# All six feed-forwards of a two-block network by seven products of halves

### Which function is being tuned?

```python
def rmsnorm(x, gain=None):
    y = xf * lax.rsqrt(jnp.mean(xf * xf, axis=-1, keepdims=True) + EPS)
    ...

def swiglu(h, wg, wu, wd):
    return (jax.nn.silu(h @ wg) * (h @ wu)) @ wd
...
def swiglu_2(h, w_gate, w_up, w_down):
    return (jax.nn.silu(h @ w_gate) * (h @ w_up)) @ w_down
```

### What does the change do?

The seven-product form is used in the later groups of all six feed-forwards. For the five with 512 tokens the products have 256 columns: 84 for a panel. In the second block, x is multiplied by weight and root in fp32 during the first group's `up` (`ve_scaled`), its token sums are formed there and its halves split anew during the first `down`, so the later groups need no root at evacuation. Panels of the seven-product stages use slots 0 and 1 of the split weights; `op` turns the numbering of their eighths by four where the panel before the stage had slot 1. In the loop of VectorE, the lower right quarter (`lower_right`, C22) is formed at the end of its own pass and not at the start of the next. ff1 keeps its normalised x as ff0 does.

A condensed diff (the many places where an index q of SH, SL or SE becomes op(up, q) are shown by three):

```diff
 GROUPS = {f"{s}{l}": [8, 8, 6] for s in ("ff", "a", "b") for l in range(2)} | {"ff0": [4, 6, 6, 6]}
-SEVEN = {f"ff0.up{g}" for g in (1, 2, 3)}
+SEVEN = {f"ff0.up{g}" for g in (1, 2, 3)} | {f"{name}.up{g}" for name in ("ff1", "a0", "b0", "a1", "b1") for g in (1, 2)}
 PANEL = NC * 2 * P
 EPS = 1e-6
 MOD = 6 * NC
@@ -75,6 +75,8 @@
 
 def slot_of(n):
 
+    if n >= FOUR and n in SEVENS:
+        return SEVENS[n][1] % 2
     if n < FOUR or FIRST["in0"] + 4 <= n < FIRST["out0"]:
         return n % 2
     return (n - FIRST["in0"]) % 4 if n < FIRST["out0"] else (n - FIRST["out0"]) % 4
...
@@ -114,10 +116,10 @@
     at, n, wide = {}, 1, wide_starts()
     for i in range(N_PANELS):
         at[i] = []
-        if i + 1 in SEVENS or i in SEVENS:
+        if i in SEVENS:
             n = i + 2
             continue
...
+           "ff1": seven_buffers("ff1", first, SEQ, ("HH", "HL", "XH", "XL"), base + 219 * 1024 - 256 - 4 * 4 * PANEL)}
     shelf = Shelf(first)
     YS = [shelf.take(f"YS{s}", [P, SEQ]) for s in range(2)]
     second = shelf.at
     tile = 4 * NC * SEQ
+    def seven_places(name, b, shelf):
+
+        half, ks = SEQ // 2, (slice(0, NC // 2), slice(NC // 2, NC))
+        tokens = (slice(0, half), slice(half, SEQ))
+
+        def part(what, dt, at):
+            return nc.alloc_sbuf_tensor_at(f"{what}_{name}", [P, NC // 2, half], dt, offset=at)[:]
+
+        more = {"G": [b["GA"][:], RS[:, 0:SEQ]], "TH": {}, "TL": {}, "TE": {}}
+        more["F"] = nc.alloc_sbuf_tensor_at(f"F_{name}", [P, 4, NC // 2, half], F32, offset=second)
+        tail = nc.alloc_sbuf_tensor_at(f"XR_{name}", [P, NC, TOK], F32R, offset=base)
+        more["TH"]["t1"], more["TL"]["t1"] = tail[:, ks[0], SEQ:TOK], tail[:, ks[1], SEQ:TOK]
+        more["TE"]["t1"] = X[:, ks[1], SEQ:TOK]
+        size = 16 * half
+        t2_high = shelf.at
+        shelf.at += size
+        for t, high, low in (("t2", t2_high, first), ("t3", stats, stats + size)):
+            more["TH"][t], more["TL"][t] = part(f"{t}H", F32R, high), part(f"{t}L", F32R, low)
+            more["TE"][t] = part(f"{t}E", F32, low)
+        more["U"] = shelf.take(f"U_{name}", [P, SEQ])
+        more["s0"] = shelf.take(f"s0_{name}", [P, half])[:]
+        more["s2"], more["s1"] = SS[:, SEQ:TOK], [RS[:, SEQ:TOK], M[:, 2:4, :].rearrange("p j n -> p (j n)")]
+        XE = nc.alloc_sbuf_tensor_at(f"XE_{name}", [P, NC, SEQ], F32, offset=second + 3 * tile)
...
 
 
 
+        def op(up, q):
+
+            return q if slot_of(FIRST[up] - 1) == 0 else (q + 4) % 8
...
-            ac.wait_ge(*V[(name, "t2" if t == "t1" else t, "sum")])
+            if t[0] == "B":
+                ac.wait_ge(*B[(f"{name}.up0", 2 * GROUPS[name][0] - 1)])
+                ac.wait_ge(*V[(name, "F", NC - 1)])
+            else:
+                ac.wait_ge(*V[(name, "t2" if t == "t1" else t, "sum")])
             A.up(ac.activation(b["TH"][t], b["TE"][t], ACT.Copy), (name, t, "H"))
...
                     for r, (w, x) in enumerate(((SH, "TH"), (SH, "TL"), (SL, "TH"))):
-                        mm = te.matmul(PS[:, banks[f](i), 0:half], w[:, q, k * P:(k + 1) * P], b[x][t][:, k, :],
+                        mm = te.matmul(PS[:, banks[f](i), 0:half], w[:, op(up, q), k * P:(k + 1) * P], b[x][t][:, k, :],
                                        start=first and k == 0 and r == 0, stop=k == NC // 2 - 1 and r == 2,
                                        skip_group_check=not first)
                 B.up(mm, (up, f, i))
...
-            V.up(ve.tensor_tensor(SE[:, 7, :], quarter(n, 3), quarter(n, 2), ALU.add), (up, "a1", i))
+            V.up(ve.tensor_tensor(SE[:, op(up, 7), :], quarter(n, 3), quarter(n, 2), ALU.add), (up, "a1", i))
             ve.wait_ge(*V[(up, "a1", i)])
             V.up(ve.tensor_tensor(quarter(n, 3), quarter(n, 3), quarter(n, 0), ALU.add), (up, "a3", i))
 
         def ve_seven_ahead(up, i):
...
             ve.wait_ge(*A[(up, "A1 high", i)])
-            V.up(ve.tensor_tensor(SL[:, 4:6, :].rearrange("p q n -> p (q n)"), quarter(n, 0, 2),
-                                  SH[:, 4:6, :].rearrange("p q n -> p (q n)").bitcast(F32), ALU.subtract),
+            V.up(ve.tensor_tensor(SL[:, op(up, 4):op(up, 4) + 2, :].rearrange("p q n -> p (q n)"), quarter(n, 0, 2),
+                                  SH[:, op(up, 4):op(up, 4) + 2, :].rearrange("p q n -> p (q n)").bitcast(F32), ALU.subtract),
                  (up, "A1 low", i))
 
...
             for i in range(n):
-                if i:
-                    lower_right(i - 1)
-                V.up(low("a1", 1, SE[:, 7, :], i), (up, "a1 low", i))
+                V.up(low("a1", 1, SE[:, op(up, 7), :], i), (up, "a1 low", i))
                 V.up(low("a3", 0, quarter(p0 + i, 3), i), (up, "a3 low", i))
                 ve.wait_ge(*B[(up, "P2", i)])
                 ve.wait_ge(*A[(up, "s0", i)])
@@ -2597,9 +2632,9 @@
                 L.up(low("a4", 3, quarter(p0 + i, 1), i), p0 + i)
                 if i:
                     hidden_low(i - 1)
+                lower_right(i)
                 if i + 1 < n:
                     ve_seven_a2(up, i + 1)
-            lower_right(n - 1)
             ve_split(p0 + n)
             lower_left(n - 1)
             hidden(n - 1)
...
         def ve_halve(g):
             V.up(ve.tensor_scalar(col("post", g * NC, NC), col("post", g * NC, NC), 0.5, None, ALU.mult))
 
+        def ve_scaled(name, b, c, g3):
+
+            half = SEQ // 2
+            V.up(ve.scalar_tensor_tensor(b["F"][:, 2 * (c // 4):2 * (c // 4) + 2, c % 4, :],
+                                         X[:, c, 0:SEQ].rearrange("p (h n) -> p h n", h=2), col("pre", g3 * NC + c),
+                                         RN[:].rearrange("p (h n) -> p h n", h=2), ALU.mult, ALU.mult), (name, "F", c))
+
+        def ve_token_sum2(name, b, t):
+            F, E = b["F"], b["TE"]
+            ve.wait_ge(*V[(name, "F", NC - 1) if t in ("t1", "t3") else (name, {"t2": "t3", "t4": "t2"}[t], "sum")])
+            a, c, op = {"t1": (F[:, 0], F[:, 1], ALU.subtract), "t3": (F[:, 1], F[:, 3], ALU.subtract),
+                        "t2": (E["t3"], F[:, 0], ALU.subtract), "t4": (E["t2"], F[:, 2], ALU.add)}[t]
+            V.up(ve.tensor_tensor(E[t], a, c, op), (name, t, "sum"))
+
         def te_ffn2(name, before):
...
                 else:
-                    te_gemm(up, nk, NC, b["XH"], b["XL"], False, lambda k: None, evac_up)
+                    te_seven(up, nk, b, SEQ // 2)
                 ready = lambda k: te.wait_ge(*V[(up, "HL", k)])
                 if g < len(GROUPS[name]) - 1:
                     te_gemm(down, 4, nk, b["HH"], b["HL"], False, ready, evac_down)
...
 
-                ac_gemm(up, nk, evac_up)
+                def beside_down(p, j):
+                    later = f"{name}.up{g + 1}"
+                    if j == 0 and g == 0 and p < 3:
+                        for t in (("B11", "B21", "B22"), ("t1", "t3"), ("t2",))[p]:
+                            ac_tokens(name, b, t)
+                    if j == 0 and p == 3:
+                        ac_seven_ahead(later, 0)
+                        ac_seven_a2(later, 0)
+
+                if g:
+                    ac_seven(up, nk, b, SEQ // 2, SEQ)
+                else:
+                    ac_gemm(up, nk, evac_up)
                 if g < len(GROUPS[name]) - 1:
-                    ac_gemm(down, 4, lambda m, j: None)
+                    ac_gemm(down, 4, lambda m, j: None, beside_down)
 
         def ve_ffn2(name, g3):
             b, Y, gate = ffn[name], ffn[name]["Y"], gates_of(name)
...
                         V.up(ve.tensor_tensor(Y[:, m, :], PS[:, j, :], Y[:, m, :], ALU.add), (down, "x", m))
-                ve_gemm(up, nk, evac_up)
+                def beside_up(p, j):
+                    if j == 1 and p >= 4:
+                        for c in ((0, 1, 2), (3, 4, 5), (6, 7), ())[p - 4]:
+                            ve_scaled(name, b, c, g3)
+                        for t in ((), (), ("t1",), ("t3",))[p - 4]:
+                            ve_token_sum2(name, b, t)
+
+                def beside_down(p, j):
+                    later = f"{name}.up{g + 1}"
+                    if j == 0 and g == 0 and p < 3:
+                        for t in (("B11", "B21", "B22"), ("t1", "t3"), ("t2",))[p]:
+                            ve_tokens(name, b, t)
+                            if t == "B22":
+                                ve_token_sum2(name, b, "t2")
+                                ve_token_sum2(name, b, "t4")
+                    if j == 0 and p == 3:
+                        ve_seven_sums(later, 0)
+                        ve_seven_ahead(later, 0)
+                        ve_seven_more(later, 0)
+                        ve_seven_a2(later, 0)
+
+                if g:
+                    ve_seven(up, nk, b, SEQ // 2, SEQ)
+                else:
+                    ve_gemm(up, nk, evac_up, beside_up)
                 if g < len(GROUPS[name]) - 1:
-                    ve_gemm(down, 4, evac_down)
```

(62 more changed lines are left out.)

### Where does the old version spend its time?

One profiled execution on the slowest core, in us unless ns is written; L12 is line 12 of the kernel. 1 busy time (PEld: TensorE's weight loads), 2 busy tenths in 40 slices (PEclk: granted clock), 3 DMA queues, 4 the chain that ended last, 5 costly groups with the idle time before them and its releaser, 6 DMA issues.

```text
span 3770.3 us, 50137 instructions
## 1 busy us (share of the span) xinstructions
PE 3638.5 (97%) x21134; PEld 3060.6 (81%) x21134; DVE 1973.1 (52%) x2798; ACT 1269.8 (34%) x1795; POOL 160.3 (4%) x129
## 2 busy tenths in 40 slices
PE   7999999999999889999999999899999999999998
PEld 5876788999978568888888897598888888888887
DVE  4125766755671476433554467674447444566345
ACT  3114434433441344322432233442234223334222
POOL 0001210000000111000000002000000000010000
PEclk9999899999999999999999999999999999999999
DMA  6414111222121131222232222023222222222221
GB/s 257 156 63 157 36 36 67 79 79 90 56 91 66 41 103 55 91 101 96 105 112 101 91 100 74 28 101 108 94 97 102 97 96 101 101 79 102 100 101 56
DMA packets 51374, 345.46 MB, mean 92 GB/s; under 512 B 5793, under 2 KB 8001, under 8 KB 12241
## 3 DMA queue, kind: packets, MB, share of 16 engines
q1 hardware_dynamic: 43632, 305.29, 22.6%
q0 software_dynamic: 5216, 34.88, 2.4%
q10 hardware_dynamic: 2304, 2.10, 0.2%
HBM read 340.14 MB, written 2.10 MB: 91 GB/s over the span
## 4 chain that ended last, share of the span: by engine, by line
PE 87%; DVE 6%; ACT 3%; issue 2%; POOL 1%; DMA 1%; SPq 0%; DVEq 0%; ACTq 0%; POOLq 0%
PE PS L539 42%; PE PS L572 20%; PE PS L2403 7%; PE PS L541 4%; PE PS L1322 2%; PE PS L2281 2%; PE PS L1338 1%; DVE nmax_a L1471 1%; PE PS L1377 1%; PE PS L1909 1%; PE PS L1616 1%; DVE WL L516 1%; ACT WH L511 1%; PE PS L881 1%; PE PS L951 1%
## 5 line engine op out<-in xcount | busy, mean ns | idle before, releaser
L516 DVE TENSOR_TENSOR WL<-raw,WH 128x2048 fp32r<-128x2048 f32 x246 | 563.4, 2292 | 294.0 <-ACT WH L511 293.8
L511 ACT ACTIVATE WH<-raw 128x2048 fp32r<-128x2048 f32 x246 | 468.4, 1906 | 477.9 <-PE PS L539 346.6
L539 PE MATMUL PS<-XL_b,WH 128*128 128x512 f32 x448 | 174.3, 389 | 0.0
L539 PE MATMUL PS<-XH_b,WL 128*128 128x512 f32 x448 | 174.3, 389 | 0.0
L539 PE MATMUL PS<-XL_a,WH 128*128 128x512 f32 x448 | 174.3, 389 | 0.0
L539 PE MATMUL PS<-XH_b,WH 128*128 128x512 f32 x448 | 174.3, 389 | 0.0
L539 PE MATMUL PS<-XH_a,WL 128*128 128x512 f32 x448 | 174.3, 389 | 0.0
L539 PE MATMUL PS<-XH_a,WH 128*128 128x512 f32 x448 | 174.3, 389 | 0.0
L572 PE MATMUL PS<-XHq,WH 128*128 128x512 f32 (+1 forms) x448 | 159.2, 355 | 2.6 <-DVE XLq L2941 2.6
L572 PE MATMUL PS<-XHq,WL 128*128 128x512 f32 (+1 forms) x448 | 154.1, 344 | 0.0
L572 PE MATMUL PS<-XLq,WH 128*128 128x512 f32 (+1 forms) x448 | 153.9, 344 | 0.0
(11 more groups left out here) (532 smaller groups left out, 9350.9 us busy)
## 6 DMA issues: line engine op xcount, KB each, us to landing
raw<-in_panels SPq DMA_DIRECT2D x264, 1024.0 KB, 4.8
ada_win<-in_ada_panels POOLq DMA_DIRECT2D x18, 1024.0 KB, 5.1
ada_at<-in_ada_panels SPq DMA_DIRECT2D x14, 1024.0 KB, 4.8
piece<-in_ada_panels SPq DMA_DIRECT2D x20, 512.0 KB, 6.8
ada_start<-in_ada_panels POOLq DMA_DIRECT2D x6, 1024.0 KB, 18.2
FX<-in_dft_x POOLq DMA_DIRECT2D x2, 2048.0 KB, 8.0
X<-in_xT SPq DMA_DIRECT2D x4, 768.0 KB, 11.1
out<-X ACTq DMA_DIRECT2D x16, 128.0 KB, 1.7
```

Source lines behind the costliest of these rows:

```text
L511: H.up(ac.activation(WH[s].rearrange("p k n -> p (k n)"), raw[:, n % 2, :], ACT.Copy), n)
L516: L.up(ve.tensor_tensor(WL[s].rearrange("p k n -> p (k n)"), raw[:, n % 2, :], WH[s].bitcast(F32).rearrange("p k n -> p (k n)"), ALU.subtr ...
L539: t = te.matmul(PS[:, j, :], lhsT, x[:, k, 0:SEQ], start=st, stop=end)
```

### How long did it take before?

| what | value |
|---|---|
| time, median of 3 runs | 3776.44 us (3775.22 to 3778.19) |
| profiled execution's own time, span | 3771.93 us, 3770.3 us |
| TensorE (PE) busy | 3638.5 us, 97% |
| weight loads (PEld) busy | 3060.6 us, 81% |
| VectorE (DVE) busy | 1973.1 us, 52% |
| ScalarE (ACT) busy | 1269.8 us, 34% |
| chain that ended last | PE 87%, DVE 6%, ACT 3%, issue 2% |
| of it, products L539, L572, L2403 | 42%, 20%, 7% |
| mean granted TensorE clock | 0.981 |
| panel loads | 264 of 1024 KB, median 4.8 us from issue to landing |

### What did the forecast say?

TensorE bounded the kernel, but a load loop would take back most of 59 us. Group edges gave 2.5 us a feed-forward, less 0.5 us per change to the down stage: 1.5 us each, 8 us in all; 3769 us, range 3740 to 3800.

### Did it help?

The edit cost 0.68% of the run time.

The changed kernel took 3797.10 us (median of 4 runs, 3795.15 to 3807.46), the kernel before, run again beside it, 3777.32 us (3775.22 to 3783.02): a ratio of 1.0068, with a 95% interval of 1.0055 to 1.0081. It is slower by 0.7%. The profiled execution has a span of 3796.5 us, 26.2 us more than before.

The account below looks back on a forecast made before the run.

Parts of the forecast that it names:

- the new scaling and splitting lies beside TensorE's work in the first group: First group of a feed-forward: the added scaling and splitting runs beside TensorE's products; no time was put on it.
- the loop of the loads: Seven-product passes: load of 4.7 us, VectorE's ordered work of 6.1 us and a handover give a 10.9 us period.
- the 59 us: Seventy changed panels: 0.84 us less each would go if TensorE stayed the limit; most expected to be taken back.
- a gain of 0.6 us: Seven-product groups: a group of 8 panels ends about 0.6 us earlier, one of 6 about 1.9 us.
- two passes of each group escape the loop: Group edges: the first two panels are loaded during the stage before, so they avoid the loop; 2.5 us a feed-forward.
- The sum for five feed-forwards: Five changed feed-forwards: 2.5 us gained in each from groups ending earlier, before the cost of changing to the down stage.
- The handover to the down stage: Each change to the down stage: the next panel's split follows the last quarters, costing about 0.5 us.
- The other side: Loop handovers cost more: period 11.3 us, some 50 panels lose 0.4 us each, about 3790 us; slower given 0.30.

### Why was the prediction wrong?

**The main cause.** The forecast was 3769 us, 8 us faster than before; measured were 3797.10 us against 3777.32 us. The kernel became 0.7% slower because, in the first down stage of each of the four feed-forwards of the second block, VectorE splits and sums x for the later groups before it empties TensorE's first bank. That lengthened these stages by 25.8 us together, and the fewer products gave only 5.5 us against it, since the load of the panels set the pace of the seven-product stages. With part of that work moved behind the evacuation, and no work less, these stages took 20.9 us less, and the ratio to the kernel before went from 1.0068 to 1.0024.

**The step that failed** was the sentence that the new scaling and splitting lies beside TensorE's work in the first group. It put this work at nothing in the sum, and named no place for it in VectorE's order. For the amount there was room: VectorE was busy 52% of the span in the kernel before, and with part of the work moved the four stages took 44.7 to 44.8 us, against 43.5 us before the change and 49.6 to 50.8 us in the changed kernel. But VectorE took its instructions in order: a result that had been complete for 8 us was not copied until the work in front of the copy was done. That work stood ahead of the copy out of the first of two banks, 5.8 us in one piece, behind a panel's split of 2.29 us. In b0 the copy came 3.5 us too late for TensorE, and behind the 3.87 us between two starts the next products started 0.43 us apart and not 0.227 until the clock was back. For a product of 512 columns the Trainium skill gives 427 ns at the lower clock ("TensorE: Matmul & The Clock Gate", section "Wait — 56ns, not 53.3ns?"), and the trace agrees; at the higher one it gives 216 ns, where this trace has 227, and the measurement decides. A second, smaller part of the step: within the first result of the same stage TensorE waited 0.5 to 0.7 us for the last part of the hidden activations. VectorE came late to it, with the scaling of x and the sums t1 and t3 of x's quarters done on the way (the last, t3, took 1.22 us just ahead of the last hidden product), where in the kernel before VectorE waited 2.5 us for TensorE at that product. This is read from the order and was not tested alone.

**What was right: the loop of the loads.** The prediction said that a pass, which is one panel of the seven-product stage, would be set by the load of 4.7 us and some 6.1 us of VectorE's ordered work, 10.9 us in all, as long as a panel took before, so that most of the 59 us by which the products are shorter would not appear. The trace shows 6.01 and 4.88 us, 10.89 us. Taken out in two ways, the loop gave way to TensorE's limit both times: with the low part of a4, whose end lets the next load start, made earlier in VectorE's order the pass was 10.06 us and the kernel some 30 us faster than the changed one, and with only half of each panel loaded and the order left as it was, it was 10.06 us too.

**Sizes that were off.** I gave a group of 8 panels a gain of 0.6 us and one of 6 a gain of 1.9 us. Measured were 0.04 to 0.3 and 0.5 to 1.1 us; the middle passes came as forecast, so the shortfall is at a group's ends. The forecast had two passes of each group escape the loop: in a0 the first took 10.36 us in the group of 8 and 10.05 us in the group of 6, but the second took 11.51 and 10.92 us. The sum for five feed-forwards, put at 12.5 us, was 5.5 us. Nor did the 59 us, named as what would go if TensorE stayed the limit, appear when the loop was out of the way: with passes at 10.06 us and both moves in the kernel, a second and a third up together took 7.3 us less than before in a0 (82.90 and 62.16 us for 87.04 and 65.28), and five times that is 36 us. Most of the rest is in the last pass of each of the ten groups, 11.88 us. The handover to the down stage was forecast at 0.5 us, and TensorE's wait there for the split of the panel was 0.53 us in b0.

**A term that was missing.** The last down stages took 8.5 us more, 8.3 us of it in a0, b0 and a1. It seems that the loads of their panels start late, since each waits for a part in VectorE's order, so that splits of 2.29 us come between the results and the sums of the norm. TensorE's timeline and, as the third number from the end, the granted clock (0.66) at the end of b0's last down, in the changed kernel:

```profile
2841.23 0.61 PE L695 MATMUL PS<-one,SS 128*128 128x1 f32 x4 [1.31 <-DVE SS L2839]
```

```profile
2841.00:2846.00 5.00, 4.77 (x27) 4.77 (x28) 1.20 (x5) 0.66 (x3) 0.00 (x0) 0.66 0.46 188
```

A wait of 1.3 us for the norm's sum, and soon behind it products at the lower clock. In the run with part of the first down's work moved, which leaves this stage's code as it is, the wait was 1.18 us at the same place, the products behind it stayed at the full rate, and the stage took 35.95 us and not 37.58. So some 1.6 us of the 3.1 us in b0 are the lower clock, which came in one execution and not in the other. None of the runs isolated the wait itself; its reason is read from the order of the loads and splits, not shown.

**The other side.** The strongest way to a slower kernel was named as handovers in the loop that cost more, a pass of 11.3 us. The time it gave, about 3790 us, was near the 3797.1 us measured, but the mechanism was not the one: the passes in the middle of a group stayed at 10.7 to 11.2 us. That 3797.1 us lies inside the stated range of 3740 to 3800 us is luck, since no term of the sum was the stall that made it.

### What carries over to other kernels?

Before work is put beside a matrix stage on an engine that works in order, look for the evacuation behind it: what counts is the longest piece ahead of the copy out of a bank, against the time until TensorE needs that bank, and not the engine's busy share. When a pass gets shorter, add up the loop of its buffers (last use, load, ordered work to the next last use), because what was hidden in the longer pass may set the new one; here the cure was to make the last use earlier in the order. Two losses of this kind can add up simply, as here, and then each can be sought alone.

### What I had not expected of the hardware

With nearly the same stall in each, the four first downs grew by 6.1 to 7.2 us, by how long the lower clock lasted behind it. After 3.8 us between two starts (3.5 us of them idle) the products of 512 columns started 0.42 to 0.43 us apart for 2.1 us in b0 and for 4.7 us in b1; in a0 the first ones behind the gap still came at the full rate, and then 3.0 us at the lower one. At the end of b0's last down a step of 1.59 us (1.3 us idle) was followed by products of 256 columns 0.21 us apart for 2.8 us, where they are 0.12 us apart otherwise; in the run with part of the first down's work moved, a step of 1.46 us (1.2 us idle) at the same place was followed by products at the full rate. A load of half a panel took 3.7 us, not half of the 4.7 us of a whole one: by these two numbers the second half of the bytes costs 1.0 us, so an estimate is that some 2.7 us of a load do not depend on its size.
